# PEER's pair selection: PSUM scratch replaced by SBUF, and the two token halves interleaved

## The diff under test

The scratch of the selection (`eq`, two of the three `limits`, and `caf`) moves from PSUM to free columns of the SBUF tensor `big`. `eq` gets a place for each of the two halves of the tokens, so `select` runs compare, multiply and reduce each for both halves before it waits. The number and the shape of the instructions stay as they are.

```diff
-    spare = k.ps[:, 4:6, :].rearrange("p b n -> p (b n)")
-    limits = [big[:, 11520:11776], spare[:, 256:512], spare[:, 512:768]]
+    limits = [big[:, 11520 + 256 * n:11776 + 256 * n] for n in range(3)]
     bits = big[:, 12288:12544].bitcast(U32)
-    eq = k.ps[:, 0:4, :].rearrange("p b n -> p (b n)").rearrange("p (h a b) -> p h a b", h=PH, a=PTOP)
+    eq = big[:, 14336:18432].rearrange("p (t h a b) -> p t h a b", t=TT, h=PH, a=PTOP)
...
-    caf = spare[:, 768:1024].rearrange("p (t h n) -> p t h n", t=TT, h=PH)
+    caf = big[:, 20736:20992].rearrange("p (t h n) -> p t h n", t=TT, h=PH)
...
             def select(side, op, keys_, values):
                 for tt in range(TT):
-                    st.wait()
-                    st.link(v.tensor_tensor(eq, bc(caf[:, tt].unsqueeze(3), [P, PH, PTOP, PTOP]),
+                    st.done(v.tensor_tensor(eq[:, tt], bc(caf[:, tt].unsqueeze(3), [P, PH, PTOP, PTOP]),
                                             bc(keys_.unsqueeze(1).unsqueeze(1), [P, PH, PTOP, PTOP]), op))
-                    st.link(v.tensor_tensor(eq, eq, bc(values(tt).unsqueeze(2), [P, PH, PTOP, PTOP]), ALU.mult))
-                    st.done(v.tensor_reduce(pick[:, side, tt, :].rearrange("p (h a) -> p h a", h=PH), eq, AX.X, ALU.add))
+                st.wait()
+                for tt in range(TT):
+                    st.done(v.tensor_tensor(eq[:, tt], eq[:, tt], bc(values(tt).unsqueeze(2), [P, PH, PTOP, PTOP]), ALU.mult))
+                st.wait()
+                for tt in range(TT):
+                    st.done(v.tensor_reduce(pick[:, side, tt, :].rearrange("p (h a) -> p h a", h=PH), eq[:, tt], AX.X, ALU.add))
```

## The computation

```python
def peer(h, w_q, sub_keys, u_tab, v_tab):            # 8 heads, 128 keys a side, top 16
    ...
        q = (xc @ w_q).reshape(T, PEER_HEADS, 2, PEER_QDIM // 2)
        s = jnp.einsum('thcd,hcnd->thcn', q, sub_keys, preferred_element_type=f32)
        sv, si = lax.top_k(s, PEER_TOPK)
        comb = (sv[:, :, 0, :, None] + sv[:, :, 1, None, :]).reshape(T, PEER_HEADS, PEER_TOPK * PEER_TOPK)
        cv, ci = lax.top_k(comb, PEER_TOPK)
        i1 = jnp.take_along_axis(si[:, :, 0], ci // PEER_TOPK, axis=-1)
        i2 = jnp.take_along_axis(si[:, :, 1], ci % PEER_TOPK, axis=-1)
        eidx = i1 * PEER_NKEYS + i2
        w = jax.nn.softmax(cv, axis=-1)
        u = u_tab[eidx]
        a = jax.nn.gelu(jnp.einsum('td,thkd->thk', xc, u, preferred_element_type=f32)) * w
        return jnp.einsum('thk,thkd->td', a.astype(v_tab.dtype), v_tab[eidx])
    ...
```

## The kernel as it stood

| | before |
|---|---|
| median of 3 runs | 3656.97 us |
| profiled execution, its own time | 3656.97 us |
| profiled execution, span | 3655.2 us |
| TensorE matmul busy | 3318.5 us (91%) |
| VectorE busy | 2323.8 us (64%) |
| ScalarE busy | 1733.8 us (47%) |
| GpSimd busy | 1128.7 us (31%) |
| mean granted TensorE clock | 0.943 |
| DMA | 590.85 MB, mean 162 GB/s |

### Its profile

One profiled execution on the slowest core, in us unless ns is written; L12 is line 12 of the kernel. 1 busy time (PEld: TensorE's weight loads), 2 busy tenths in 40 slices (PEclk: granted clock), 3 DMA queues, 4 the chain that ended last, 5 costly groups with the idle time before them and its releaser, 6 DMA issues. The chain is left out here.

```text
span 3655.2 us, 64998 instructions
## 1 busy us (share of the span) xinstructions
PE 3318.5 (91%) x21042; PEld 2971.0 (81%) x21042; DVE 2323.8 (64%) x4622; ACT 1733.8 (47%) x3502; POOL 1128.7 (31%) x1079
## 2 busy tenths in 40 slices
PE   7997999997399996898899999997899979999997
PEld 7987898987289874897779999986569968899996
DVE  7965687877777545597745555554467794455555
ACT  6547545452244541456544444454245574444443
POOL 2143121212512000077753333300003786333333
PEclk9998999997699997999999999997589999999999
DMA  5531687862167551442255555553024405555554
GB/s 180 177 127 47 221 320 253 329 242 68 46 245 293 170 184 41 163 164 76 90 169 185 186 186 184 184 167 125 1 81 156 161 5 186 168 186 186 185 186 146
DMA packets 163125, 590.85 MB, mean 162 GB/s; under 512 B 18597, under 2 KB 19237, under 8 KB 162729
## 3 DMA queue, kind: packets, MB, share of 16 engines
q1 hardware_dynamic: 143824, 521.95, 43.2%
q10 hardware_dynamic: 19160, 67.18, 4.8%
HBM read 588.00 MB, written 1.06 MB: 161 GB/s over the span
## 5 line engine op out<-in xcount | busy, mean ns | idle before, releaser
L318 PEld LDWEIGHTS ps<-hT,parts 128*128 128x128 f32 x12864 | 1597.8, 193 | 76.7 <-DVE parts L142 37.8
L318 PE MATMUL ps<-hT,parts 128*128 128x256 f32 x12864 | 1613.9, 285 | 45.4 <-DVE parts L142 22.6
L142 DVE TENSOR_TENSOR parts<-ring,parts 128x512 fp32r<-128x512 f32 x1786 | 1183.9, 698 | 616.2 <-ACT parts L137 607.3
L137 ACT ACTIVATE parts<-ring 128x512 fp32r<-128x512 f32 x1930 | 1156.6, 628 | 587.3 <-PE ps L318 556.0
L318 PE MATMUL ps<-parts,gatedT 128*128 128x512 f32 x4128 | 1010.5, 397 | 8.0 <-DVE parts L142 8.0
L318 PEld LDWEIGHTS ps<-parts,gatedT 128*128 128x128 f32 x4128 | 764.4, 190 | 175.4 <-POOL gatedT L1048 8.3
L1184 POOL TENSOR_TENSOR gatedT<-acted,iota 128x256 fp32r<-128x256 f32 x264 | 166.6, 631 | 1436.4 <-PE ps L318 1196.3
L1155 ACT ACTIVATE acted<-ps 128x256 f32<-128x256 f32 x264 | 101.9, 386 | 589.8 <-PE ps L318 589.7
L142 POOL TENSOR_TENSOR parts<-ring,parts 128x512 fp32r<-128x512 f32 x144 | 185.1, 1306 | 596.0 <-ACT parts L137 594.8
L1187 POOL TENSOR_TENSOR gatedT<-acted,gatedT 128x256 fp32r<-128x256 f32 x264 | 314.2, 1190 | 20.7
L1168 DVE TENSOR_TENSOR acted<-acted,big 128x256 f32<-128x256 f32 x176 | 74.7, 424 | 362.5 <-ACT acted L1155 362.5
(11 more groups left out here) (335 smaller groups left out, 2122.9 us busy)
## 6 DMA issues: line engine op xcount, KB each, us to landing
ring<-wts SPq DMA_DIRECT2D x965, 512.0 KB, 3.5
big<-mod_wts ACTq DMA_DIRECT2D x112, 512.0 KB, 4.8
big<-rows SPq DMA_DIRECT2D x15, 512.0 KB, 5.3
big<-mod_bias ACTq DMA_DIRECT2D x14, 512.0 KB, 4.3
big<-mod_rows SPq DMA_DIRECT2D x4, 512.0 KB, 4.6
big<-peer_keys SPq DMA_DIRECT2D x2, 1024.0 KB, 4.8
x<-x_in SPq DMA_DIRECT2D x1, 1024.0 KB, 5.0
big<-s_bc ACTq DMA_DIRECT2D x4, 256.0 KB, 3.4
```

The source lines that it names most:

```text
L137: act.activation(self.part(n, half, 0), self.raw(n, half), ACT.Copy).then_inc(self.hi_done, 1)
L142: v.tensor_tensor(self.part(n, half, 1), self.raw(n, half), self.part(n, half, 0).bitcast(F32), ALU.subtract).then_inc(self.lo_done, 1)
L318: last = pe.matmul(out, a(x), b(y), start=start and x + y == 0, stop=stop and x == 1)
```

## Timing with the edit

The edit cost 0.69% of the run time.

The change makes the kernel slower: 3678.75 us median (3675.82 to 3688.41, 5 runs) against 3654.99 us (3652.04 to 3657.12, 5 runs); the ratio is 1.0069, 95% interval 1.0054 to 1.0086. The profiled execution spans 3674.9 us, against 3655.2 before, at the same mean granted clock of 0.943.

The account below looks back on a forecast made before the run. The prediction took TensorE to bound the stage; -0.7 and +6.4 us on VectorE both fit into its 12.85 us of idle time, so the sum was 0 us, twice: 3,657 us, unchanged, range 3,651 to 3,662.

Parts of the forecast that it names:

- The 2,048-wide operations stay at one element per cycle whether they read PSUM or SBUF: VectorE's wide selection operations: same rate from PSUM (2.30 us for 2,048) and SBUF (1.29 us for two of 512).
- A wait for GpSimd costs VectorE at most 6.4 us, against 12.85 us of slack: VectorE in the selection: waits of 5 x 1.28 = 6.4 us at worst fit its 12.85 us idle before tile 36.
- Five casts and scalings may wait: Small VectorE operations in the selection, now SBUF to SBUF, may each wait out a GpSimd subtraction of 1.28 us.
- The removed waits save VectorE 0.7 us in each PEER: Three of five waits go inside each of two selections: 6 x 0.12 = 0.7 us less on VectorE, off the path.
- The strongest way to the other side: VectorE's wide SBUF operations and GpSimd slow each other; twelve double, 15 us beyond slack per PEER; about 3,687 us; slower: 0.04.
- milder form: GpSimd is held up beyond its 0.33 us of rest and TensorE stalls, 1 to 3 us in all; no separate chance.

## Afterwards

### Why the prediction of no change was wrong

**The main cause.** After the change, the wide compares and multiplies (128x2048) read both inputs from SBUF. Such an operation and GpSimd's subtraction, which also reads two SBUF operands, run by turns. Of the 16 wide operations 14 took about 3.3 us instead of 2.3, and the subtractions beside them up to 3.3 us instead of 1.3; the other two began while GpSimd was idle and kept 2.29 us. GpSimd makes the low parts of the weights that TensorE consumes at once, so there is one stall of TensorE of 1.2 to 1.6 us for each of the 16 wide operations: 24.6 us of such waits instead of 2.4. These 22.2 us are most of the 23.8 us between the medians (3654.99 to 3678.75 us). Measured over the two stages that hold the selection, the loss is 2 x 12.9 = 25.8 us. It was shown by placement: with one input of every wide operation back in PSUM, the new order, the missing waits and the wide buffer in SBUF kept, the kernel took 3655.02 us, as long as before (3653.78 us on the same chip), and the waits were 2.4 us again. Some short operations touch PSUM again there too; that these are not the cause is shown further down by the kernel with only the small scratch in SBUF.

**"The 2,048-wide operations stay at one element per cycle whether they read PSUM or SBUF": the step that failed.** For it the prediction used two 512-wide subtractions in SBUF that took 1.29 us together. They ran on VectorE at the end of the stage, when GpSimd had finished; the wide operations run while GpSimd is at work. The rate was right for VectorE alone and for one SBUF input (with the other in PSUM, 2.28 us), and wrong for two against a busy GpSimd.

The Trainium skill, "SBUF — State Buffer", section "Who interferes with whom", says that a VectorE instruction with two SBUF inputs contends with a GpSimd instruction that reads SBUF, and one with at most one SBUF input, outside the two-port modes, does not. The traces agree: with two SBUF inputs either VectorE's operation (3.3 us) or GpSimd's subtraction (up to 3.4 us) was held up, or both; with one, whichever it was and wherever the output went, the operation took 2.3 us and no subtraction more than 1.5.

**A wait for GpSimd costs VectorE at most 6.4 us, against 12.85 us of slack: too small a size, a slack that held, and only half of the price.** The prediction saw the exclusion in the old trace (a 256-wide operation wholly in SBUF took 1.43 us where its neighbours took 0.42) and counted it only for the engine that was seen waiting. VectorE's chain ended 12.4 us later, since its wide operations and its last one waited too, and yet VectorE still idled 11.59 us before its next tile came. The cost lay on the other side: GpSimd had 0.33 us of rest per tile of 2.88 us, so a subtraction held up by 2 us reaches TensorE for the greater part, as a stall of 1.2 to 1.6 us. In the sum this term stood at nothing.

**Five casts and scalings may wait: they did, at no cost.** The small operations from the first scaling to the last cast took 11.0 us instead of about 4.9. Most of them waited for a subtraction to end, also scalings and casts with a single input (1.38 and 1.27 us instead of 0.42). The 6.1 us more lie within the 6.4 that the prediction allowed for them. They are too short to hold GpSimd up beyond its rest. With the small scratch in SBUF and the wide buffer left in PSUM, TensorE passed this stretch in 120 matmuls without a gap; that kernel lost 6.5 us (3660.23 against 3653.78), by its wide compares.

**The removed waits save VectorE 0.7 us in each PEER: right, and immaterial.** With one input in PSUM each selection's six wide operations took 13.45 us instead of 13.87, so the size was right (0.8 us in each PEER), and it moved nothing at the end; with everything in SBUF but the old order and waits the kernel took 3677.74 us, as slow as the change. The interleaving neither helps nor harms by an amount that the medians show.

**The strongest way to the other side had the right pair of engines and the wrong path.** The prediction gave it little chance and put it at 3,687 us, by VectorE overrunning its slack after twelve wide operations had doubled to 4.6 us. What happened is 3.3 us for seven of the twelve (one compare kept 2.29 and the four reduces 2.28), no overrun, and direct stalls of TensorE behind GpSimd. Its "milder form", GpSimd held up by more than its rest, was this very path, priced at 1 to 3 us; it was worth 22 us of waits.

The two parts add up to less than the whole: the wide buffer alone in SBUF (multiplies collide) cost 6.9 us, the small scratch alone (compares collide) 6.5 us, and both together 23.8 us. By the length of the two stages it is 9.8, 9.2 and 25.8 us, and by the stalls 8.2, 7.6 and 22.2 us over before. Of the 6.4 us that the stalls of the parts lack, 2.4 are the waits behind ScalarE's table load, which were there before and are subtracted once for each part; the rest is the size of single stalls. When colliding operations follow each other, the stalls after the first are about 1.6 us; with unhindered ones in between some are 1.03 to 1.33. As for the medians, the two partial kernels have runs up to 12 us above theirs, so their losses are known to a few microseconds only.

### What to carry to other kernels

Before moving an operand from PSUM to SBUF, count the SBUF inputs of each VectorE operation and ask what GpSimd does meanwhile: one input in PSUM kept 2,048-wide operations clear of GpSimd, and the place of the output did not matter for them. The count alone is not enough: 256-wide scalings and casts with their one input and their output in SBUF waited for GpSimd too (1.38 us), and a reduce did not. A wait between two engines has two sides; price it on the engine with the least rest ahead of the bottleneck, here GpSimd with 0.33 us, and not only on the one whose instruction looks long. A duration taken as evidence for a rate must come from a stretch where the same neighbours are at work.

### What the runs showed of the hardware that was not expected

Under back-to-back collisions the two engines alternate: VectorE ends one 2,048-wide operation and GpSimd one 512-wide subtraction every 3.27 us, and TensorE follows with 1.69 us of work and 1.58 us idle. Which side pays differs: with the wide buffer alone in SBUF a multiply that began 0.04 us ahead of a subtraction kept 2.29 us, and the subtraction took 3.38.

A 2,048-wide reduce with its one input in SBUF took 2.28 us beside a working GpSimd, and 2.29 us from PSUM. The Trainium skill, "SBUF — State Buffer", section "Who interferes with whom", says that a reduce never contends on this chip, and the trace agrees.

A 256-wide scaling wholly in SBUF took 0.28 us when it did not have to wait for GpSimd, against 0.42 us with PSUM, but 1.38 us when a subtraction was in its way.
